# A streaming-encoder layer on eight cores: unit 0 prepared among the own tiles, the attention's softmax inside the levels of units 0 and 1

## The chip, the cores and the metric

The kernel runs on all eight NeuronCores of one Trainium2 chip, cores 0 to 3 on one die and 4 to 7 on the other. Each core computes 128 of the 1024 positions and no core waits for another. The time of a run is that of the slowest core, in device microseconds (us); the metric is the median over runs. A profiled execution adds a trace of every core. Five engines work side by side, each on its own queue in order: TensorE (PE, and PEld for its weight loads), VectorE (DVE), ScalarE (ACT), GpSimd (POOL) and SyncE (SP), which issues the transfers.

## The reference

One layer: RMS norm and modulation, one combined input projection, two mixers side by side, an output projection, then a gated convolutional feed-forward part. Cut to what matters here:

```python
proj = h @ w_in0
q, k, v, rest = split(proj)              # attention part, recurrence part
# sliding window of two chunks of 64 positions, with a sink per head
s  = einsum(q, k_window) * HEAD_DIM ** -0.5
m  = maximum(max(s), sink)
pe = exp(s - m)
o  = (pe / (sum(pe) + exp(sink - m))) @ v_window      # s, m, exps, normed, o_mm below
# recurrence (RWKV-7), per head, state 64 x 64
state = state * w_t + (state @ a_t) b_t + v_t k_t ;  y_t = state @ r_t
x = x + g1 * (concat(rwkv_out, attn_out) @ w_out)
x = x + g2 * conv_ffn(modulate(rms_norm(x)))
```

q and k are RMS-normed per head before the scores.

## The kernel before

Each core holds a frame of 1024 positions that ends with its own 128 and computes the recurrence over the whole frame, so that nothing is exchanged. The frame is cut into two halves of 512, the eight heads into four pairs: eight units, and unit `it` is pair `it // 2`, half `it % 2`. Within a unit the recurrence is solved in chunks of 64 positions. The steps of one unit, by the names in the code:

- `decay_sum`, `decays`, `k_scaled`, `squares`, `squares_low`, `kk_sum`, `kk_norm`, `kk_unit`, `scaled`: the decays, the normed key and their products (DVE, ACT, a small sum on PE, POOL's `scaled`).
- `am_mm` multiplies the pairs within chunks, `within` masks them (DVE), POOL adds the identity; `turn` and `turned` transpose the operands through PSUM bank 7; `lt_mm` and `l_turned` transpose the matrix that is to be inverted.
- five levels (`NLEV`): in each, `double` multiplies on PE, `joint` masks on DVE (L882) and `rt_evac` copies on ACT (L470), for two groups g. Then `inverse` (DVE, L851), a correction (`miss`, `fix`), and `w_mm`.
- the chain over the eight chunks of the unit before (`chain_u`, `chain_s`, DVE's `state`, L844) runs spread over the levels of the next unit. Unit 0 has no such chain in its levels; unit 1 carries that of unit 0.

Ahead of unit 0 stand the "own tiles": eleven projections that are needed for the core's own positions alone (`own_tile`, weights through a ring of six slots `wring`, loaded by SP in twos): 0 and 1 are k and v, 2 to 5 are q, 6 (`G_TILE`) is the gate, 7 to 10 (`R_TILE` + i) are the four parts of r. `own_copy` and `own_mix` bring them out of PSUM. Among them stand the four low-rank products of units 0 and 1 (`lora`, `lora_out`).

The attention works on three chunks e: `s_qk(e)` makes scores, DVE copies them to `sb_s` and takes maxima (L799 to L812), ACT takes twelve exponentials in all (L448), DVE's `normed` divides (L819 to L823), `p_turn` transposes (PE, L1260), `probs_turned` copies (ACT, L456), `o_mm` multiplies by v and `attended` copies the result (DVE, L827). Before, the scores are made among the last own tiles, `normed` stands between the four `within` of unit 0, and `p_turn` and `o_mm` stand on PE before and behind the first `lt_mm`, ahead of unit 0's first `turn`. `am_mm` of unit 0 waits until all scores are copied, and unit 0's first blocks wait until all outputs are.

The order of everything is written out by hand in each engine's program and held together by semaphores; each engine takes its own list in order. Every matmul helper records line 1117, so the groups of TensorE are told apart by tiles.

## Time and profile before

| | |
|---|---|
| median of 3 runs | 629.05 us (628.96 to 652.59) |
| the profiled execution | 626.78 us |
| its span on the slowest core (6) | 625.0 us |
| spans of the other cores | 605.1 to 624.6 us |
| mean granted TensorE clock, core 6 and core 0 | 0.948 and 0.990 |
| busy on core 6: PE, DVE, ACT, POOL | 577.3, 422.9, 299.1, 179.3 us |

Everything below is from core 6 unless another core is named. Times in the trace count from the start of the core's span. A granted clock of 1.00 is 2.4 GHz, 0.50 is 1.2 GHz. The busy time of an engine says how long it had an instruction in hand; which of them sets the pace in a stretch is read from that stretch alone.

### The profile page before, as it was taken

To read this page: it belongs to the slowest core of one execution; us is meant where nothing else is said; L and a number is where in the kernel's file an instruction comes from. 1 tells how busy PE (TensorE), PEld (TensorE's weight loads), DVE (VectorE), ACT (ScalarE), POOL (GpSimd) and SP (SyncE) were. 2 spreads that over 40 slices of the span, in tenths; PEclk is the share of its full clock that TensorE was granted. 3 is DMA by queue.
4 is the path that set the end of the run, shared out by engine and by line. 5 is a ranking of instruction groups with operands and counts; after the bars stand their busy time and mean duration, and the time that the engine had idled before them with its cause. 6 is when DMAs were issued, how large, how long until landed. Compare 5 with 4: busy or idle time off the path is not lost.

```text
span 625.0 us, 10891 instructions; the slowest of 8 cores (605.1 to 625.0 us)
## 1 busy us (share of the span) xinstructions
PE 577.3 (92%) x4183; PEld 500.5 (80%) x4183; DVE 422.9 (68%) x842; ACT 299.1 (48%) x539; POOL 179.3 (29%) x140
## 2 busy tenths in 40 slices
PE   0799999999858999999999999999998899999996
PEld 0588888889746788878887888888877899999995
DVE  1899878764597666956695857873531557777775
ACT  4566212123745765767467665734421633333332
POOL 0301213110146443423434151612000163443441
PEclk9999999999968999999999999999999988888887
DMA  8996789754200010000100010002041799999100
GB/s 237 346 341 208 201 276 323 253 192 173 98 1 0 10 69 2 0 11 9 60 2 2 1 68 3 1 2 102 2 148 55 245 335 341 344 347 353 55 2 34
DMA packets 16546, 82.03 MB, mean 131 GB/s; under 512 B 1648, under 2 KB 2416, under 8 KB 13680
## 3 DMA queue, kind: packets, MB, share of 16 engines
q1 hardware_dynamic: 16496, 81.34, 38.7%
q8 instruction: 34, 0.56, 0.4%
q14 instruction: 16, 0.13, 0.1%
HBM read 80.81 MB, written 0.52 MB: 130 GB/s over the span
## 4 chain that ended last, share of the span: by engine, by line
PE 78%; DVE 9%; ACT 4%; DMA 3%; SPq 2%; issue 2%; DVEq 0%; ACTq 0%
PE ps L1117 75%; DMA adas<-adaw 3%; PE ps L1199 2%; DVE sh L844 1%; PE ps L1390 1%; DVE Lm L896 1%; DVE Tr L899 1%; SPq L264 1%; DVE km L736 1%; DVE Km L897 1%; SPq L276 1%; ACT L563 1%; DVE XR L851 1%; ACT XR L470 1%; SPq L258 0%
## 5 line engine op out<-in xcount | busy, mean ns | idle before, releaser
L1117 PEld LDWEIGHTS ps<-h,slot 128*128 128x128 f32 x704 | 96.0, 217 | 3.5 <-issue 1.7
L1117 PE MATMUL ps<-h,slot 128*128 128x130 f32 x704 | 96.4, 304 | 1.5 <-DVE h L1002 1.5
L1111 POOL TENSOR_TENSOR dlo<-slot,dhi 128x1024 fp32r<-128x1024 f32 x22 | 52.0, 2366 | 133.5 <-ACT dhi L603 133.5
L650 DVE SCALAR_TENSOR_TENSOR junk<-adat,cond 128x1024 f32<-128x1024 f32 x40 | 65.0, 1624 | 13.8 <-DMA adat<-adaw 11.6
L844 DVE SCALAR_TENSOR_TENSOR sh<-sh,pend,ps 64x64 f32<-64x64 f32 x128 | 35.7, 279 | 41.4 <-PE ps L1117 39.3
L470 ACT ACTIVATE XR<-ps 128x512 fp32r<-128x512 f32 x80 | 47.6, 597 | 33.1 <-PE ps L1117 32.6
L882 DVE TENSOR_TENSOR Pm<-ps,con 128x256 fp32r<-128x256 f32 x80 | 33.3, 422 | 37.7 <-PE ps L1117 36.7
L1117 PE MATMUL ps<-XR,Pm 128*128 128x256 f32 x320 | 55.2, 295 | 0.0
L1093 POOL TENSOR_TENSOR Tr<-Tr,con 128x256 fp32r<-128x256 f32 x32 | 23.4, 731 | 106.5 <-DVE Tr L899 106.5
L1046 POOL TENSOR_TENSOR wlo<-wraw,whi 128x1024 fp32r<-128x1024 f32 x9 | 22.8, 2539 | 97.5 <-ACT whi L348 97.5
L1030 DVE TENSOR_TENSOR alo<-gu,ahi 128x128 fp32r<-128x128 f32 x22 | 45.4, 2063 | 0.8
L608 ACT ACTIVATE gu<-ps,vec 128x128 f32<-128x128 f32 x44 | 17.8, 454 | 57.6 <-PE ps L1117 57.6
L1117 PE MATMUL ps<-HI,whi 128*128 128x512 f32 x144 | 44.9, 392 | 0.0
L1117 PE MATMUL ps<-LO,whi 128*128 128x512 f32 x144 | 44.4, 390 | 0.0
L1117 PE MATMUL ps<-HI,wlo 128*128 128x512 f32 x144 | 44.4, 389 | 0.0
L1117 PEld LDWEIGHTS ps<-XR,Pm 128*128 128x128 f32 x320 | 43.0, 190 | 1.6 <-issue 1.6
L1117 PE MATMUL ps<-Pm,XR 128*128 128x128 f32 x256 | 41.1, 283 | 2.3 <-ACT XR L470 1.5
L1117 PEld LDWEIGHTS ps<-Pm,XR 128*128 128x128 f32 x256 | 33.6, 191 | 8.0 <-issue 5.4
L1018 DVE SCALAR_TENSOR_TENSOR gu<-ps,vec,gu 128x128 f32<-128x128 f32 x44 | 15.3, 347 | 32.3 <-ACT gu L608 32.3
L461 ACT ACTIVATE vu<-ps 64x128 f32<-64x128 f32 x64 | 17.5, 273 | 40.4 <-PE ps L1117 38.9
L348 ACT ACTIVATE whi<-wraw 128x1024 fp32r<-128x1024 f32 x9 | 9.4, 1057 | 50.1 <-DMA wraw<-wpre 50.1
L1117 PEld LDWEIGHTS ps<-HI,wlo 128*128 128x128 f32 x144 | 27.0, 188 | 5.7
(237 smaller groups left out, 1298.5 us busy)
## 6 DMA issues: line engine op xcount, KB each, us to landing
slot<-wffn SPq DMA_DIRECT2D x22, 1536.0 KB, 20.4
adat<-adaw SPq DMA_DIRECT2D x40, 512.0 KB, 7.2
wring<-wown SPq DMA_DIRECT2D x5, 1024.0 KB, 6.9
wraw<-wpre SPq DMA_DIRECT2D x9, 512.0 KB, 6.2
X<-xF SPq DMA_DIRECT2D x4, 1024.0 KB, 12.5
...
wo<-wout SPq DMA_DIRECT2D x4, 1024.0 KB, 4.9
...
```

The source lines that it names most:

```text
L461: act.activation(vu[ip % 2][HALVES[1], c, :], ps[HALVES[1], 6, 0:P], ACT.Copy).then_inc(sem("u"), 1)
L470: act.activation(Rt[:, G4[g], :], pairs(g)[:, :, 1, :], ACT.Copy).then_inc(sem("rt"), 1)
L608: act.activation(gu[:, 2 * (f % 2) + p, :], ps[:, f % 4, p * TOK + HALO:(p + 1) * TOK], ACT.Identity, bias=vec[:, c + 3:c + 4], scale=vec[ ...
L650: dve.scalar_tensor_tensor(out=junk[:, :], in0=adat[:, n % 4, :], scalar=1.0, in1=cond[:, :], op0=ALU.mult, op1=ALU.mult, accum_out=mod[:, ...
L844: dve.scalar_tensor_tensor(out=sh[d, c + 1, d], in0=sh[d, c, d], scalar=pend[ip % 3][d, c:c + 1], in1=ps[d, 6, 2 * P + d.start:2 * P + d.s ...
L882: dve.tensor_tensor(firsts(Pm[lev][:, G4[g], :], lev), firsts(quad(4 + g), lev), firsts(bc(cm(C_LEV + lev), 4), lev), ALU.mult).then_inc(s ...
L1018: step(dve.scalar_tensor_tensor(out=g, in0=u[:, 1:OWN + 1], scalar=vec[:, c + 1:c + 2], in1=g, op0=ALU.mult, op1=ALU.add))
L1030: dve.tensor_tensor(alo[:, f % 3, :], gu[:, 2 * (f % 2), :], ahi[:, f % 3, :].bitcast(F32), ALU.subtract).then_inc(sem("act_made"), 1)
L1046: pool.tensor_tensor(wlo[n % 3][:, :], wraw[n % 3][:, :], whi[n % 3][:, :].bitcast(F32), ALU.subtract).then_inc(sem("wlo_made"), 1)
L1093: pool.tensor_tensor(Tr[par][:, qs, :], Tr[par][:, qs, :].bitcast(F32), bc(ident, 2), ALU.add).then_inc(sem("t0"), 1)
L1111: pool.tensor_tensor(dlo[:, f % 4, :], slots[f % RING][:, 2 * D:], dhi[:, f % 4, :].bitcast(F32), ALU.subtract).then_inc(sem("dlo"), 1)
L1117: return pe.matmul(dst, lhsT, rhs, start=start, stop=stop, skip_group_check=True)
```

## The change

Unit 0's preparation is moved up among the own tiles. On PE the gate tile follows tile 3 and the low-rank products, then tiles 4, the key sum of unit 0, 5 and 7; the norm of q and k comes behind those. `am_mm` of unit 0 waits for the key's norm and the copy of v instead of the scores. The last two own tiles and all scores stand behind `am_mm`, the scores in banks 4 to 7. On ACT and DVE the square, the norm and the own mixes follow that order. The maxima of chunk 0 stay ahead of unit 0's levels; the rest of the softmax goes into the levels: `exps` (a half chunk each) and `maxima`, `normed`, `p_turn`, `probs_turned`, `o_mm` and `attended` for chunk 0 in unit 0, and for chunks 1 and 2 in unit 1, apart from the maxima, which are all taken in unit 0. `k_scaled(1)`, `lora_split(1)` and `kk_unit(1)` go deeper into unit 0's levels, and so does the clearing of the state `sh`. On POOL `scaled(0)` stands ahead of the staging copies. `sb_s`, `pt`, `vna` and `sm` get other places in SBUF, the exponentials overwrite the scores, and `pt` has one buffer instead of two.

```diff
-asq, asd, stg, sb_s, pt = row(12, 0, 36, ("asq", [P, 4 * QW + KW]), ("asd", [P, 4 * QW + KW]), ("stg", [P, QCH, 4 * CH]), ("sb_s", [P, QCH, 4, P]), ("pt", [P, 2, 4, P]))
-pe_ = at("pe_", 12, [P, QCH, 4, P])
-vna, sm = row(33, 0, 36, ("vna", [P, QCH, P]), ("sm", [P, QCH, 5, 4]))
+asq, asd, stg = row(12, 0, 23, ("asq", [P, 4 * QW + KW]), ("asd", [P, 4 * QW + KW]), ("stg", [P, QCH, 4 * CH]))
+sb_s, pt = at("sb_s", 132, [P, QCH, 4, P]), at("pt", 144, [P, 4, P])
...
-S_BANK = (4, 0, 2)
-P_BANK = (6, 4, 5)
+OWN_ORDER = (0, 1, 2, 3, 6, 4, 5, 7, 8, 9, 10)
+S_PLACE = ((4, 0), (6, 0), (4, 2 * P))
+P_BANK = (6, 7, 7)
...
+def own_made(m):
+    return OWN_ORDER.index(m) + 1
...
     act.activation(pl[0:2 * DL, :], pl[0:2 * DL, :], ACT.Tanh).then_inc(sem("lora_in"), 1)
-    for m in range(G_TILE):
+    squares(0)
+    for m in range(4):
         own_copy(m)
...
-    act.wait_ge(sem("pads"), 3)
-    act.wait_ge(sem("own_copied"), G_TILE)
-    act.activation(asq[:, :], aqk[:, :], ACT.Square).then_inc(sem("qsq"), 1)
     for n in range(4):
         lora_out(n // 2, n % 2, bank=n)
-    squares(0)
     own_mix(G_TILE)
     act.wait_ge(sem("own_mixed"), 1)
     act.activation(gl[0:GL, :], gl[0:GL, :], ACT.Sigmoid).then_inc(sem("lora_in"), 1)
     act.preload_act_table_set(LOGS)
+    decays(0)
+    own_copy(4)
+    kk_norm(0, bank=2)
+    own_copy(5)
+    act.wait_ge(sem("pads"), 3)
+    act.wait_ge(sem("own_copied"), G_TILE)
+    act.activation(asq[:, :], aqk[:, :], ACT.Square).then_inc(sem("qsq"), 1)
+    own_mix(R_TILE)
...
-    kk_norm(0, bank=2)
-    decays(0)
-    own_mix(R_TILE)
-    own_mix(R_TILE + 1)
-    for e in range(QCH):
+    for i in range(1, NJ):
+        own_mix(R_TILE + i)
+    def exps(e, half):
...
         act.wait_ge(sem("s_nmax"), e + 1)
-        act.wait_ge(sem("qn"), 2)
-        for g in range(4):
-            act.activation(pe_[:, e, g, :], sb_s[:, e, g, :], ACT.Exp, bias=sm[:, e, 1, g:g + 1],
+        for g in (2 * half, 2 * half + 1):
...
-        act.activation(sm[:, e, 4, :], sm[:, e, 2, :], ACT.Exp).then_inc(sem("sink_exp"), 1)
-        if e < 2:
-            own_mix(R_TILE + 2 + e)
+        if half:
+            act.activation(sm[:, e, 4, :], sm[:, e, 2, :], ACT.Exp).then_inc(sem("sink_exp"), 1)
...
-        need(act, "o_mm", e - 1)
-        act.activation(pt[:, e % 2, :, :].rearrange("p a b -> p (a b)"), ps[:, P_BANK[e], :], ACT.Copy).then_inc(sem("pt"), 1)
+        need(act, "o_mm", e)
+        act.activation(pt[:, :, :].rearrange("p a b -> p (a b)"), ps[:, P_BANK[e], :], ACT.Copy).then_inc(sem("pt"), 1)
...
-        if it == 0:
-            for e in range(QCH):
-                probs_turned(e)
...
+        if it == 1:
+            exps(1, 0)
...
+            if it == 0 and lev == 1:
+                exps(0, 1)
             for g in range(2 if lev < NLEV - 1 else 0):
                 rt_evac(it, lev + 1, g)
+            if (it, lev) in ((0, 2), (1, 1), (1, 3)):
+                probs_turned(it + (lev == 3))
...
+            if it == 0 and lev == 0:
+                exps(0, 0)
+            if it == 1 and lev < 3:
+                exps(1 + (lev > 0), (1, 0, 1)[lev])
...
     lora_split(0)
+    squares_low(0)
     decay_sum(0)
     k_scaled(0)
     own_mix(G_TILE)
-    squares_low(0)
+    kk_unit(0)
+    own_mix(R_TILE)
...
-    own_mix(R_TILE)
     own_mix(R_TILE + 1)
-    for e in range(QCH):
...
         dve.tensor_scalar(sm[:, e, 1, :], sm[:, e, 0, :], -1.0, None, ALU.mult).then_inc(sem("s_nmax"), 1)
-        if e == 0:
-            kk_unit(0)
-        if e == 1:
-            own_mix(R_TILE + 2)
...
-        if it == 0:
-            own_mix(R_TILE + 3)
-            normed(0)
...
         if it == 0:
-            normed(1)
+            own_mix(R_TILE + 2)
...
-        if it == 0:
-            normed(2)
...
         if it == 0:
+            own_mix(R_TILE + 3)
             for e in range(QCH):
-                attended(e)
+                scores(e)
             squares_low(1)
-            dve.wait_ge(sem("ada_used"), NADA - KT)
-            step(dve.memset(sh[:, :, :], 0.0))
-            done()
+            maxima(0)
...
+        if nxt and it:
             k_scaled(it + 1)
-        if not par and it + 2 < NU:
+        if it and not par and it + 2 < NU:
             lora_split(j + 1)
...
+            if (it, lev) in ((0, 2), (1, 1), (1, 3)):
+                normed(it + (lev == 3))
...
+            if it == 0 and lev == 0:
+                k_scaled(1)
+            if it == 0 and lev == 1:
+                lora_split(1)
+            if it == 0 and lev in (3, 4):
+                maxima(lev - 2)
+            if (it, lev) in ((0, 3), (1, 2), (1, 4)):
+                attended(it + (lev == 4))
+            if nxt and lev == (0 if it else 1):
                 kk_unit(it + 1)
+            if it == 0 and lev == 4:
+                dve.wait_ge(sem("ada_used"), NADA - KT)
+                step(dve.memset(sh[:, :, :], 0.0))
+                done()
...
+    scaled(0)
     pool.wait_ge(sem("qn"), 2)
     for e in range(QCH):
         pool.tensor_copy(stg[:, e, :].rearrange("p (t s) -> p t s", s=CH), qs[:, :, e * CH:(e + 1) * CH]).then_inc(sem("staged"), 1)
-    scaled(0)
...
-            pool.wait_ge(sem("o_ev"), QCH)
+            pool.wait_ge(sem("s_qk"), QCH)
...
-    for m in range(G_TILE):
+    for m in range(4):
         own_tile(m)
     pe.wait_ge(sem("mixed"), NPRE)
+    pe.wait_ge(sem("con_in"), 16)
     for n in range(4):
         lora(n // 2, n % 2, bank=n)
     own_tile(G_TILE)
+    own_tile(4)
+    pe.wait_ge(sem("lora_ev"), 4)
+    kk_sum(0, bank=2)
+    own_tile(5)
+    own_tile(R_TILE)
     pe.wait_ge(sem("qsq"), 1)
...
-    pe.wait_ge(sem("lora_ev"), 4)
     for e in range(QCH):
         last = pe.transpose(ps[:, V_BANK, e * P:(e + 1) * P], av[:, e * CH:e * CH + P], ident)
     last.then_inc(sem("v_mm"), 1)
-    kk_sum(0, bank=2)
-    own_tile(R_TILE)
     own_tile(R_TILE + 1)
-    pe.wait_ge(sem("qn"), 2)
...
+        b, c = S_PLACE[e]
+        pe.wait_ge(sem("qn"), 2)
         pe.wait_ge(sem("staged"), e + 1)
-        if e == QCH - 1:
-            pe.wait_ge(sem("vn"), 1)
-            pe.wait_ge(sem("nrm"), 1)
+        if e == 1:
+            pe.wait_ge(sem("own_mixed"), NOWN - G_TILE)
+        if e == 2:
+            pe.wait_ge(sem("s_ev"), 1)
...
-    s_qk(0)
-    s_qk(1)
-    own_tile(R_TILE + 2)
-    s_qk(2)
-    own_tile(R_TILE + 3)
...
         pe.wait_ge(sem("probs"), e + 1)
+        if e == 1:
+            pe.wait_ge(sem("aro"), 2)
+        need(pe, "o_ev", e)
         for g in range(4):
-            last = pe.transpose(ps[:, P_BANK[e], g * P:(g + 1) * P], pe_[:, e, g, :], ident)
...
+            pe.wait_ge(sem("o_ev"), 1)
...
-                pe.wait_ge(sem("s_ev"), QCH)
+                pe.wait_ge(sem("nrm"), 1)
+                pe.wait_ge(sem("vn"), 1)
...
-                pe.wait_ge(sem("o_ev"), QCH)
+                pe.wait_ge(sem("s_ev"), QCH)
...
+            need(pe, "o_ev", QCH if it > 1 else 0)
...
         if it == 0:
-            pe.wait_ge(sem("own_mixed"), NOWN - G_TILE)
-            for e in range(QCH):
-                p_turn(e)
-        if it == 0:
+            own_tile(R_TILE + 2)
+            own_tile(R_TILE + 3)
+            s_qk(0)
+            s_qk(1)
             lt_mm(0)
-            for e in range(QCH):
-                o_mm(e)
+            s_qk(2)
+            pe.wait_ge(sem("s_ev"), QCH)
...
+            if (it, lev) in ((0, 2), (1, 1), (1, 3)):
+                p_turn(it + (lev == 3))
+            if (it, lev) in ((0, 3), (1, 2), (1, 4)):
+                o_mm(it + (lev == 4))
```

`scores(e)` is the score copy alone, `maxima(e)` what followed it in the loop of before.

## Rows read from the trace of the kernel before

**Rows 1.** The page of the slowest core, its head.

```profile
span 625.0 us, 10891 instructions; the slowest of 8 cores (605.1 to 625.0 us)
```

**Rows 2.** Busy time by stretch: stretch, its length, engines' busy us (instructions), PEclk, DMA.

```profile
157.20:168.40 11.20, 9.33 (x67) 7.43 (x65) 5.34 (x9) 10.60 (x17) 0.68 (x2) 1.00 0.33 109
174.00:176.00 2.00, 0.06 (x1) 0.00 (x0) 1.93 (x4) 0.00 (x0) 1.92 (x2) 1.00 0.00 0
177.90:190.40 12.50, 8.95 (x61) 5.71 (x61) 9.99 (x29) 6.12 (x21) 3.89 (x5) 0.50 0.01 1
198.60:210.70 12.10, 10.63 (x80) 9.40 (x79) 7.62 (x15) 10.50 (x18) 7.35 (x7) 1.00 0.04 12
227.30:242.70 15.40, 15.13 (x125) 13.31 (x124) 8.05 (x24) 8.53 (x17) 6.25 (x6) 1.00 0.20 70
```

**Rows 3.** Timeline, own tiles: start, us, engine, line, operation, count, [idle before, releaser].

```profile
149.84 7.83 SPq L293 DMA_DIRECT2D wring<-wown  x3
...
153.35 0.28 ACT L412 ACTIVATE aqk<-ps 128x130 f32<-128x130 f32 x1 [1.51 <-PE ps L1117]
...
156.81 0.50 PE L1117 MATMUL ps<-plr,lwhi 64*128 64x512 f32 x2
```

**Rows 4.** Transfers issued from 149 to 151 us: count, KB, us to landing.

```profile
wring<-wown SPq DMA_DIRECT2D x1, 1024.0 KB, 5.6
```

**Rows 5.** Timeline from 164 to 180 us, the norm, scores and pair products.

```profile
164.00 1.11 ACT L332 ACTIVATE asd<-ps,vec 128x1024 f32<-128x1024 f32 x1
...
167.57 0.55 DVE L794 COPY vna<-ps 128x384 f32<-128x384 f32 x1
...
169.35 2.07 PE L1117 MATMUL ps<-X,wring 128*128 128x132 f32 x16
...
174.99 1.91 POOL L1072 TENSOR_TENSOR khb<-kb,pb 128x1024 f32<-128x1024 f32 x1
175.04 1.89 DVE L812 TENSOR_SCALAR sm<-sm 128x4 f32<-128x4 f32 x1
...
177.92 1.99 PE L1117 MATMUL ps<-kb,ar 64*64 64x128 f32 x32 [3.86 <-DVE sb_s L799]
```

**Rows 6.** Groups by line and shape, 165 to 200 us: busy us, mean ns | idle before.

```profile
L448 ACT ACTIVATE pe__109<-sb_s,sm 128x128 f32<-128x128 f32 x12 | 4.7, 390 | 6.0 <-DVE sm L812 6.0
...
L806 DVE TENSOR_REDUCE sm<-sb_s 128x4 f32<-128x512 f32 x3 | 2.1, 686 | 0.1
...
L1117 PE MATMUL ps<-aqk,stg 64*128 64x128 f32 x24 | 1.9, 288 | 0.9 <-POOL stg L1085 0.9
...
L896 DVE TENSOR_TENSOR Lm<-ps,con 128x256 f32<-128x256 f32 x4 | 1.7, 418 | 0.0
...
L943 DVE MEMSET sh<- 128x1152 f32 x1 | 1.0, 1018 | 0.2 <-issue 0.2
```

**Rows 7.** Timeline of core 0, 188 to 196 us, TensorE at full granted clock.

```profile
188.33 0.65 PE L1117 MATMUL ps<-pt,vna 128*64 128x256 f32 x4 [0.33 <-ACT pt L456]
188.91 0.33 PE L1199 MATMUL ps<-con,pkv 128*128 128x128 f32 x1
...
195.53 0.40 PE L1117 MATMUL ps<-klo,blk_r 128*128 128x512 f32 x1
```

**Rows 8.** Timeline of core 6, unit 0 from its first turn, into unit 1.

```profile
190.37 0.33 PE L1199 MATMUL ps<-con,pkv 128*128 128x128 f32 x1
...
195.88 2.37 DVE L718 TENSOR_TENSOR lwlo<-lw,lwhi 128x128 fp32r<-128x128 f32 x1
...
210.71 1.29 DVE L851 TENSOR_TENSOR XR<-ps,con 128x512 fp32r<-128x512 f32 x2 [1.43 <-PE ps L1117]
...
218.32 0.66 PE L1390 MATMUL ps<-con,Lm 128*128 128x128 f32 x4
...
233.95 0.59 DVE L844 SCALAR_TENSOR_TENSOR sh<-sh,pend,ps 64x64 f32<-64x64 f32 x2 [0.32 <-PE ps L1117]
...
234.15 0.69 PE L1117 MATMUL ps<-XR,Pm 128*128 128x256 f32 x4
```

More of the change, by code:

```diff
@@ L185, in build @@
             ("vu0", [P, NCH, P]), ("vu1", [P, NCH, P]), ("wd0", [P, NCP, 3, P]))
-        sh, aro, Y, G1, G2, mix = row(138, 0, 156, ("sh", [P, NCH + 1, P]), ("aro", [P, 2, QCH, CH]), ("Y", [P, NJ, TOK]),
-            ("G1", [P, NJ, TOK]), ("G2", [P, NJ, TOK]), ("mix", [P, KT, TOK]))
+        sh, aro, Y, G1, G2, mix, vna, sm = row(138, 0, 155.9375, ("sh", [P, NCH + 1, P]), ("aro", [P, 2, QCH, CH]), ("Y", [P, NJ, TOK]),
+            ("G1", [P, NJ, TOK]), ("G2", [P, NJ, TOK]), ("mix", [P, KT, TOK]), ("vna", [P, QCH, P]), ("sm", [P, QCH, 5, 4]))
         wd1 = at("wd1", 132, [P, NCP, 3, P])
@@ L410, in own_copy @@
                 dst = (aqk[:, 4 * QW:], av[:, :])[m] if m < 2 else aqk[:, (m - 2) * QW + QW - TOK:(m - 1) * QW]
-                act.wait_ge(sem("own_mm"), m + 1)
+                act.wait_ge(sem("own_mm"), own_made(m))
                 act.activation(dst, ps[:, OWN_BANK[m], 0:KW if m < 2 else TOK], ACT.Copy).then_inc(sem("own_copied"), 1)
@@ L794, in _, with scores, maxima @@
             dve.tensor_copy(vna[:, :, :], ps[:, V_BANK, 0:QCH * P].rearrange("p (a b) -> p a b", b=P)).then_inc(sem("vn"), 1)
-            own_mix(R_TILE)
             own_mix(R_TILE + 1)
-            for e in range(QCH):
+            def scores(e):
+                b, c = S_PLACE[e]
                 dve.wait_ge(sem("s_qk"), e + 1)
                 dve.tensor_copy(sb_s[:, e, :, :].rearrange("p (g a) b -> p g (a b)", g=2),
-                                ps[:, S_BANK[e]:S_BANK[e] + 2, 0:256]).then_inc(sem("s_ev"), 1)
+                                ps[:, b:b + 2, c:c + 256]).then_inc(sem("s_ev"), 1)
+            def maxima(e):
                 dve.wait_ge(sem("s_ev"), e + 1)
@@ L1265, in o_mm @@
                 for g in range(2):
-                    last = mm(ps[HALVES[g], P_BANK[e], 0:256], vna[:, e, HALVES[g]], pt[:, e % 2, 2 * g:2 * g + 2, :].rearrange("p a b -> p (a b)"))
+                    last = mm(ps[HALVES[g], P_BANK[e], 0:256], vna[:, e, HALVES[g]], pt[:, 2 * g:2 * g + 2, :].rearrange("p a b -> p (a b)"))
                 last.then_inc(sem("o_mm"), 1)
```

11 lines of the change are left out of this document (6 added, 5 removed).

## The prediction

> **What bounds the kernel now.** I read the page first: a span of 625.0 us on the slowest core, in which TensorE is busy almost throughout [rows 1]. Then busy time by stretch on that core [rows 2], which shows where it is not. From 174 to 176 us TensorE works 0.06 of 2.00 us at the full granted clock; from 177.9 to 190.4 the granted clock is 0.50, that is the lower level of 1.2 GHz, and VectorE is busy 9.99 of 12.50 us. That is the softmax of the sliding window standing ahead of unit 0 of the recurrence. The levels of unit 0 (198.6 to 210.7) and unit 1 (227.3 to 242.7) are different: TensorE 10.63 of 12.10 and 15.13 of 15.40 us. So the change takes work out of a stretch that VectorE bounds and puts it into two stretches, of which the second has no TensorE time to spare. The timelines then give the instants [rows 3, 5, 7, 8].
>
> **The start of unit 0.** Tile 3 of the own tiles ends at about 153.3 us (its copy starts at 153.35), and the four low-rank products take 156.81 to some 158.0 before, 1.2 us [rows 3]. They now follow tile 3 and end at 154.5. Next stands the gate tile (6), whose load SP issues at 149.84 as before, because it waits for two finished tiles [rows 3]; it lands 5.6 us later [rows 4], at 155.4. TensorE waits 0.9 us that it didn't wait before. SP's last own load waits for six tiles, 1.7 us later than now, and is wanted only after 170: nothing. A tile takes 1.8 us (2.07 us busy, the next ones overlapping [rows 5]), so tile 6 is done at 157.2.
>
> From there ScalarE is the string, since its queue is in order: gate mix, sigmoid, table load, decays, the norm of unit 0, two copies, then the square of q and k. Before, it was busy 10.60 us from 157.2 to 168.4 [rows 2]. Out of that I take the four sigmoids and two squares of 512 columns, at half of the 1.11 us that 1024 columns take, some 3.6, and the two passes of the q norm, 2.2 [rows 5], which come later: 4.8 are left. With two copies of 0.28 [rows 3] and 1.1 for the turn through VectorE and hand-overs it is 6.5, so the square ends at 163.7, far later than now. TensorE's sum is four passes of 512 columns, 1.6 to 1.9 by the 0.40 of one [rows 7]. From the logarithm of the norm to the end of the v copy passed 4.1 us (164.00 to 168.12 [rows 5]). The pair products of unit 0, which wait for that copy, start at 170.0 instead of 177.92 [rows 5]. POOL's products for unit 0 stand ahead of the staging copies now; three of them follow VectorE's kk at about 164 and take at most 1.9 us each [rows 5], so the copies, wanted behind 170, lose nothing.
>
> Behind that start VectorE sets the pace: first half of the pair products 0.6, kk of unit 1 0.5, twelve masking operations at 0.33 from start to start (0.42 busy [rows 6]) 4.0, two own mixes 0.7, hand-overs 0.3: 176.1. TensorE's own tiles 9 and 10 (3.6 us) end at 174.8 beneath it. Then three score copies of 512 columns (0.69 each, as the reduction of that width) with the 0.6 us of score products between them [rows 6]: the last is out at 179.1. TensorE's new wait for all three holds unit 0's turns and everything behind them. The first turn starts at 179.1 against 190.4 [rows 8]: **11.2 us earlier**.
>
> **Unit 0 from its first turn to its inverse.** Before 20.3 us (190.37 to 210.71 [rows 8]): 8.2 to the first doubling, 12.1 in the levels. The first part shortens to 7.0: on core 0, whose clock was back at full, TensorE was through with the key sum of unit 1 7.0 us after its first turn (188.91 to 195.93 [rows 7]); then it waited for VectorE, whose low-rank split had taken 2.37 us beside POOL [rows 8], and that split and the scaled key now come later. The levels get those two (2.1 us), one normalisation of probabilities (0.69 for the product, 0.4 for two small ones), the maxima of the second chunk (0.7 for the add, 0.69 [rows 6], four small ones 0.6) and one output copy (0.4): 5.6 us for VectorE, which idles 4.5 of 12.1 there [rows 2]. At best 1.1 us is left over; at worst, where none fits a gap, 5.6. ScalarE gets 1.75 of exponentials (0.39 each, twelve in all [rows 6], plus sums) and 0.6 of copy, with 1.6 idle. I take 3.3, the middle, since both queues are nearly full. Net: 7.0 + 12.1 + 3.3 against 20.3, **2.0 us lost** (−0.1 to 4.4).
>
> **Behind the inverse** VectorE now does the maxima of the third chunk (1.1) and the clearing of the state (1.02 [rows 6]) before unit 2's kk, and ScalarE's squares and then the turned inverse wait for that. Of these 2.1 us a part hides where ScalarE waits for TensorE in any case; I take **1.3 lost** (0 to 2.1). Two exponentials stand ahead of unit 1's turned tiles on ScalarE: **0.85 lost** (0 to 1.0).
>
> **Unit 1's levels** are full on TensorE [rows 2], so what enters counts whole: four transposes at 0.53 (0.66 busy for four of that shape [rows 8]) and the two output products at 0.58 (0.65 busy at full clock, 188.33 to 188.91 [rows 7]), two chunks: 2.2. And they wait: in level 1 the state update ends at 234.54 and TensorE's level at 234.8 [rows 8]; the normalisation can start only behind the update and takes 1.1, so the transposes wait some 1.0, and as much in level 3. With 2.0 of waits it is **4.2 lost**; without any 2.2, with twice as long 6.2. The staging of unit 2 is not touched: the output copies fall into VectorE's idle time (7.35 of 15.40 us).
>
> **Free edits.** Buffers moved and scores in other banks cost nothing as such. POOL's five clears wait for the score products instead of the attention outputs and are still ahead of the levels.
>
> **Sum.** 11.2 − 2.0 − 1.3 − 0.85 − 4.2 = 2.85 us gained. The profiled execution took 626.78 us (span 625.0), which becomes 623.9; the median of the runs, 629.05, stands 2.3 above that, so I predict **626 us**. Unit 2 and all behind it shift as one piece, as TensorE is full there.
>
> **Rivals.** *The gaps take it all.* Unit 0's levels lose only the 1.1 (minus the 1.3 of the earlier doubling), the exponentials hide, and unit 1 pays the 2.2 alone: 11.2 + 0.1 − 1.3 − 2.2 = 7.8, 621 us. For it: VectorE's 4.5 and 7.35 idle us. Against: both queues are in order and each level hands over four times.
>
> *VectorE blocked beside POOL (slower).* POOL is busy 7.35 of 12.1 us in unit 0's levels [rows 2], and the moved work is just the kind that stood still beside it: the negation of 4 columns took 1.89 us, starting 0.05 behind POOL's 1.91 us product and ending with it [rows 5]; the low-rank split took 2.37 [rows 8]. Each such stop costs up to 1.9, some 1.7 more than the operation. Four stops beyond those in my sum (key, split, normalisation, maxima) cost 6.8: 4 us slower, 633. It decides from two stops on (2.85 / 1.7). Against: operations that read PSUM kept 0.4 us beside POOL. The Trainium skill, "SBUF — State Buffer", section "SBUF: two separate sides", says that VectorE and GpSimd share one pair of ports as an exclusive lock, whichever starts first holding it for its whole instruction; the row of the negation agrees.
>
> *The clock falls anyway.* It fell when TensorE had stood nearly still from 174 to 177.9 [rows 2, 5]. My schedule's longest pause is 2 us (168 to 170). If it falls for 170 to 187, pair products (1.99 us at half clock [rows 5], 0.9 more), the two tiles (3.6 more, 1.2 of it hidden), score products (1.0) and turns (1.2 on core 6 against core 0) cost 5.5: 631.5.
>
> *Unit 0 does not start earlier*, because the string on ScalarE is longer than I have it: without the 7.9 at the pair products the gain is 3.3 and the losses 8.35: 634.
>
> **How the numbers follow.** Forecast (623 to 629) 0.50; gaps 0.17; blocked VectorE 0.17; clock 0.10; no earlier start 0.04; anything else 0.02. The range reaches from the gaps case with its waits at nothing (619) to the blocked case (633). About 2%, 12.6 us, is what can be told from no change. Faster than that would need the whole 11.2 and more, 0.04; slower than that several rivals together, 0.03; within it 0.93. Most of the chance lies on the faster side of zero, but small.
>
> **What would show it.** Pair products of unit 0 at about 170 and its first turn at 179 on the core that answers; granted clock 1.00 throughout 165 to 200; unit 0's turn to inverse 21 to 24 us; unit 1's levels 19 to 20 us with TensorE waiting for probabilities twice. Wrong would be: ScalarE's square of q and k well behind 164, VectorE operations of 2 us in the levels, or a first turn behind 185.

## The result and the profile after

The changed kernel took 640.56 us (median of four runs) where the kernel before took 629.0: the ratio is 1.0175, with a 95% interval of 1.0135 to 1.0214. Run again on another chip, beside the kernel before, it took 624.11 against 611.6 us, ratio 1.0200 (1.0174 to 1.0226). The forecast was 626 us, 0.995 of the kernel before; the change is about 2% slower. From the pair products of unit 2 to the end every core takes 360.7 to 361.3 us at full clock and 377 to 378 where the feed-forward part was granted 0.81, in both kernels alike, and the chips differ in that; so times of different chips are compared as ratios only, and the difference of the kernels lies ahead of unit 2.

The page's head of the changed kernel answers to [rows 1]; the kernel's own time in that execution was 640.52 us:

```profile
span 638.7 us, 10905 instructions; the slowest of 8 cores (616.2 to 638.7 us)
```

Four instants of each core's timeline cut the stretch ahead of unit 2 into stages: the first own tile of TensorE, the first turn of unit 0, the first addition of the inverse of a unit, the first pair product of the next one. Means over the eight cores, in us (least and greatest in brackets):

| stage | before | change forecast | changed | difference |
|---|---|---|---|---|
| first own tile to first turn of unit 0 | 47.2 (47.0 to 47.7) | -11.2 | 37.1 (35.9 to 38.2) | -10.1 |
| first turn to inverse of unit 0 | 19.5 (19.1 to 20.7) | +2.0 | 28.6 (27.3 to 28.9) | +9.1 |
| inverse to pair products of unit 1 | 4.7 | +1.3 | 7.6 (6.1 to 8.6) | +2.9 |
| pair products to inverse of unit 1 | 27.3 | +0.85 + 4.2 | 38.0 (37.7 to 39.0) | +10.7 |

Most of the earlier start is there. The two stretches of levels cost 20 us where 7 were forecast. The timeline of core 6 of the changed kernel shows where (start, us, engine, line, operation, count, [idle before, releaser]; POOL is GpSimd, DVE VectorE, PE TensorE):

```profile
168.63 1.99 PE L1137 MATMUL ps<-kb,ar 64*64 64x128 f32 x32 [2.17 <-DVE vna L808]
...
179.36 0.33 PE L1219 MATMUL ps<-con,pkv 128*128 128x128 f32 x1 [0.79 <-DVE sb_s L813]
...
194.76 1.18 POOL L1089 TENSOR_TENSOR ar<-kk,pb 128x512 f32<-128x512 f32 x1 [2.13 <-DVE t L756]
194.80 1.23 DVE L771 TENSOR_SCALAR G<-gg,vec 128x130 f32<-128x130 f32 x1
...
195.95 1.38 DVE L773 SCALAR_TENSOR_TENSOR G<-bon,vec,gg 128x130 f32<-128x130 f32 x1
...
197.25 0.41 DVE L893 TENSOR_TENSOR Pm<-ps,con 128x256 fp32r<-128x256 f32 x1
197.25 1.91 POOL L1092 TENSOR_TENSOR khb<-kb,pb 128x1024 f32<-128x1024 f32 x1
...
197.58 1.60 DVE L830 TENSOR_TENSOR sm<-sm 128x4 f32<-128x4 f32 x1
...
199.42 0.81 DVE L834 TENSOR_TENSOR sb_s<-sb_s,sm 128x512 f32<-128x512 f32 x1
...
200.29 1.12 PE L1278 MATMUL ps<-con,sb_s 128*128 128x128 f32 x4 [3.79 <-DVE sb_s L834]
...
208.21 0.69 DVE L862 TENSOR_TENSOR XR<-ps,con 128x512 fp32r<-128x512 f32 x1 [0.98 <-PE ps L1137]
...
235.48 1.91 POOL L1092 TENSOR_TENSOR khb<-kb,pb 128x1024 f32<-128x1024 f32 x1
235.66 2.27 DVE L834 TENSOR_TENSOR sb_s<-sb_s,sm 128x512 f32<-128x512 f32 x1
...
237.99 1.11 PE L1278 MATMUL ps<-con,sb_s 128*128 128x128 f32 x4 [3.56 <-DVE sb_s L834]
...
248.69 0.16 DVE L830 TENSOR_TENSOR sm<-sm 128x4 f32<-128x4 f32 x1
...
249.10 0.69 DVE L834 TENSOR_TENSOR sb_s<-sb_s,sm 128x512 f32<-128x512 f32 x1
...
249.85 0.66 PE L1278 MATMUL ps<-con,sb_s 128*128 128x128 f32 x4 [0.90 <-DVE sb_s L834]
```

Read it from top to bottom. Pair products at 168.63 and first turn at 179.36 stand where 170 and 179.1 were forecast; before, they stood at 177.92 and 190.37 [rows 5, 8]. In level 2 of unit 0 VectorE's scaling of the gate (L771) starts 0.04 us behind GpSimd's product of kk (L1089) and ends with it. The sum of four columns that opens the first normalisation (L830) starts behind GpSimd's product of 1024 columns (L1092) and takes 1.60 us; the same line takes 0.16 us for chunk 2, when GpSimd is through. TensorE, whose queue is in order, stands 3.79 us ahead of the turn of the probabilities (L1278). In unit 1 the same two engines meet again, the product of the probabilities (L834) takes 2.27 us instead of 0.69, and TensorE stands 3.56 us. Chunk 2 meets nothing and TensorE waits 0.90, close to the 1.0 that the forecast had for each chunk of unit 1.

The second half of the loss is in busy time by stretch on the same core (stretch, its length, busy us of PE, PEld, DVE, ACT and POOL with instructions, granted clock, DMA), which answers to [rows 2]:

```profile
168.00:172.00 4.00, 3.37 (x38) 3.07 (x39) 3.31 (x10) 0.00 (x0) 2.04 (x4) 0.58 0.00 0
172.00:182.00 10.00, 7.01 (x64) 5.80 (x62) 7.30 (x17) 3.50 (x7) 6.51 (x8) 1.00 0.00 0
182.30:185.70 3.40, 3.31 (x16) 3.34 (x17) 0.43 (x1) 1.28 (x2) 2.17 (x2) 0.50 0.00 0
187.80:196.50 8.70, 7.24 (x55) 6.34 (x53) 6.80 (x15) 8.59 (x23) 3.15 (x3) 1.00 0.00 0
196.50:200.30 3.80, 0.01 (x2) 0.02 (x1) 3.73 (x6) 0.51 (x2) 3.72 (x5) 0.88 0.10 35
200.30:209.00 8.70, 8.70 (x35) 6.84 (x35) 3.32 (x10) 3.17 (x5) 0.53 (x1) 0.50 0.01 2
234.40:238.00 3.60, 0.04 (x2) 0.01 (x1) 3.50 (x4) 0.60 (x1) 3.52 (x4) 0.85 0.01 2
238.00:247.00 9.00, 9.00 (x42) 7.39 (x43) 2.22 (x6) 4.31 (x13) 0.54 (x1) 0.50 0.01 2
```

The granted clock dips to a mean of 0.58 behind the wait for v, is 1.00 from 172 to 182, and 0.50 (1.2 instead of 2.4 GHz) from 182.3 to 185.7, in the turns of unit 0. It is 1.00 in the first levels, up to the wait for the probabilities, and 0.50 for 8.70 us behind it, in which TensorE is busy for 8.70 us: a stretch where TensorE sets the pace now has half its clock. Before, the same levels ran at 1.00 throughout [rows 2]; its half clock lay from 177.9 to 190.4, where VectorE set the pace. The half clock in the turns costs about 1.5 us of unit 0: core 0, which was at 1.00 there, took 27.3 us from first turn to inverse, the seven others 28.8 to 28.9. What made it fall there is not shown.

### The profile page after: what moved, and what is told of

It is laid out like the page before. It is cut to its first block, busy times and chain, and to the rows that moved or that the text cites. A ratio compares the mean times of both kernels' runs of the same rounds, so it can differ in the third digit from the quotient of the medians.

```text
span 638.7 us, 10905 instructions; the slowest of 8 cores (616.2 to 638.7 us)
## 1 busy us (share of the span) xinstructions
PE 585.5 (92%) x4183; PEld 508.0 (80%) x4183; DVE 417.4 (65%) x842; ACT 299.5 (47%) x539; POOL 180.9 (28%) x140
## 4 chain that ended last, share of the span: by engine, by line
PE 78%; DVE 9%; DMA 4%; ACT 4%; issue 3%; SPq 2%; DVEq 0%; ACTq 0%
PE ps L1137 74%; DMA adas<-adaw 3%; PE ps L1219 2%; DVE sh L855 1%; PE ps L1410 1%; DVE Lm L907 1%; SPq L268 1%; DVE Tr L910 1%; DMA wring<-wown 1%; DVE km L748 1%; DVE Km L908 1%; DVE sb_s L834 1%; SPq L280 1%; SPq L262 1%; DVE sm L830 0%
## 5 line engine op out<-in xcount | busy, mean ns | idle before, releaser
L662 DVE SCALAR_TENSOR_TENSOR junk<-adat,cond 128x1024 f32<-128x1024 f32 x40 | 59.0, 1474 | 18.9 <-DMA adat<-adaw 16.9
L893 DVE TENSOR_TENSOR Pm<-ps,con 128x256 fp32r<-128x256 f32 x80 | 33.6, 423 | 46.4 <-PE ps L1137 45.3
L1137 PE MATMUL ps<-XR,Pm 128*128 128x256 f32 x320 | 58.0, 306 | 0.0
L1137 PEld LDWEIGHTS ps<-XR,Pm 128*128 128x128 f32 x320 | 45.5, 200 | 2.0 <-issue 2.0
L1137 PE MATMUL ps<-Pm,XR 128*128 128x128 f32 x256 | 42.9, 292 | 2.3 <-ACT XR L475 1.5
L1137 PEld LDWEIGHTS ps<-Pm,XR 128*128 128x128 f32 x256 | 35.4, 200 | 7.9 <-issue 6.2
L1038 DVE SCALAR_TENSOR_TENSOR gu<-ps,vec,gu 128x128 f32<-128x128 f32 x44 | 15.2, 346 | 32.2 <-ACT gu L620 32.2
L1137 PEld LDWEIGHTS ps<-LO,whi 128*128 128x128 f32 x144 | 27.0, 188 | 5.8
```

The source lines that it names most:

```text
L662: dve.scalar_tensor_tensor(out=junk[:, :], in0=adat[:, n % 4, :], scalar=1.0, in1=cond[:, :], op0=ALU.mult, op1=ALU.mult, accum_out=mod[:, ...
L893: dve.tensor_tensor(firsts(Pm[lev][:, G4[g], :], lev), firsts(quad(4 + g), lev), firsts(bc(cm(C_LEV + lev), 4), lev), ALU.mult).then_inc(s ...
L1038: step(dve.scalar_tensor_tensor(out=g, in0=u[:, 1:OWN + 1], scalar=vec[:, c + 1:c + 2], in1=g, op0=ALU.mult, op1=ALU.add))
L1137: return pe.matmul(dst, lhsT, rhs, start=start, stop=stop, skip_group_check=True)
```

## The experiments

**The theory**: VectorE's normalisations stand beside GpSimd's products for the next unit and are stopped by them; TensorE stands behind them in its queue; and behind each wait it is granted half its clock, where it has no time to spare. **The rivals**: VectorE's queue is simply too long there, whatever GpSimd does; the clock falls there whatever TensorE does; the loss lies elsewhere, in the earlier start or behind. Expectations given as times are on the scale of the first chip, where the kernel before takes 629 us; on the chips of the experiments it takes 611.2 to 611.8, so results are given as ratios to the kernel before on the same chip, with 95% intervals. Where a difference of two ratios is given in us, it is times 611.6, and it often spans two chips. The stages are those of the table above, and one more, from unit 1's inverse to the pair products of unit 2; means over the eight cores of the profiled execution, in us (the row of the kernel before is from the first chip):

| kernel | ratio | to first turn | to inverse 0 | to pair products 1 | to inverse 1 | to pair products 2 |
|---|---|---|---|---|---|---|
| before | 1 | 47.2 | 19.5 | 4.7 | 27.3 | 4.4 |
| changed, again | 1.0200 | 36.5 | 28.2 | 7.0 | 38.0 | 4.4 |
| GpSimd behind the probabilities | 1.0015 | 36.9 | 22.8 | 5.9 | 32.4 | 4.4 |
| waits filled | 1.0058 | 36.9 | 25.0 | 5.9 | 34.6 | 4.4 |
| products left out | 0.9937 | 37.0 | 22.1 | 7.2 | 28.0 | 4.4 |
| turn a level later | 1.0096 | 36.8 | 26.5 | 7.3 | 32.4 | 5.1 |
| both (GpSimd behind, turn later) | 0.9995 | 37.4 | 23.0 | 6.1 | 30.5 | 5.5 |
| both, filled | 0.9973 | 36.4 | 22.9 | 6.2 | 29.8 | 5.5 |
| both, moved | 0.9890 | 37.2 | 21.6 | 4.7 | 29.0 | 5.5 |
| both, moved, filled | 0.9887 | 36.3 | 21.3 | 4.7 | 29.0 | 5.5 |
| both, moved, without GpSimd's wait | 1.0138 | 37.3 | 26.7 | 8.1 | 33.0 | 5.1 |

### The changed kernel again, beside the others

> The changed kernel as it is, beside the others of this set, so that all of them stand against the same runs of the kernel before. Theory: 1.014 to 1.022 of the kernel before; TensorE's waits for the probabilities of chunks 0 and 1 at 3.5 to 3.9 us each, the granted clock at 0.50 for 8 us or more behind each of them on most cores. Rival (part of the loss came from a die held at a lower clock towards the end): 1.005 or less here.

Ratio 1.0200 (1.0174 to 1.0226). So the first chip's lower clock towards the end is no part of the loss, and all of it is ahead of unit 2. The waits and the half clock behind them are there again.

### GpSimd's products behind the probabilities

```diff
                 need(pool, "ar_mm", 2 * j)
+                need(pool, "probs", it if it < 3 else 0)
                 pool.tensor_tensor(kb[:, :, 0, :], ...
```

> GpSimd's scaled products for units 1 and 2 wait until the probabilities of chunks 0 and 1 are made; nothing else differs from the changed kernel. Theory (VectorE's normalisations are stopped beside those products, TensorE stands behind them, and after the stop the granted clock falls): the four-column sum of each normalisation is back at 0.15 to 0.2 us instead of 1.60 and 1.24, TensorE's waits for the probabilities shrink from 3.79 and 3.56 us to 1.2 or less, the granted clock stays 1.00 through the levels of units 0 and 1, unit 0 takes 21 to 23 us from first turn to inverse instead of 28.85, unit 1's levels 19 to 21 instead of 26.5, and the time is 625 to 630 us. Rival (VectorE's own queue is too long there, whatever GpSimd does): the waits stay above 2.5 us and the time at 636 to 641. Rival (the clock falls in these stretches whether TensorE stands or not): waits shrink, the clock still shows 0.50 for some 10 us in each, the time is 633 to 637.

Ratio 1.0015 (1.0003 to 1.0027): one wait on an engine off the critical path gives back 0.0185, or 11.3 us. Timeline of core 1 of this kernel:

```profile
194.19 0.15 DVE L830 TENSOR_TENSOR sm<-sm 128x4 f32<-128x4 f32 x1
...
194.59 0.69 DVE L834 TENSOR_TENSOR sb_s<-sb_s,sm 128x512 f32<-128x512 f32 x1
...
195.33 0.66 PE L1279 MATMUL ps<-con,sb_s 128*128 128x128 f32 x4 [0.25 <-DVE sb_s L834]
195.45 1.28 POOL L1088 TENSOR_TENSOR kb<-km,pinv 128x512 f32<-128x512 f32 x1 [10.23 <-DVE sb_s L834]
...
199.25 1.92 POOL L1093 TENSOR_TENSOR khb<-kb,pb 128x1024 f32<-128x1024 f32 x1
199.30 1.89 DVE L827 TENSOR_SCALAR sm<-sm 128x4 f32<-128x4 f32 x1
...
201.91 1.16 PE L1138 MATMUL ps<-XR,Lm 128*128 128x128 f32 x8 [1.04 <-DVE XR L862]
...
230.35 0.66 PE L1279 MATMUL ps<-con,sb_s 128*128 128x128 f32 x4 [0.90 <-DVE sb_s L834]
```

The normalisation is back at 0.15 and 0.69 us, the waits at 0.25 and 0.90. VectorE's queue is as long as it was, so that rival falls. The gate's two operations take 0.28 and 0.35 us here, so what the stops add in the changed kernel can be summed: 0.95 and 1.03 for those two, 1.45 and 0.12 for the normalisation, 3.55 in all, which is what TensorE's wait loses (3.79 to 0.25). In unit 1 it is 1.08 (1.24 for 0.16) and 1.58, 2.66 in all, against 3.56 to 0.90. But GpSimd's products, later now, meet the maxima of chunk 1: the negation of four columns (L827) takes 1.89 us beside L1093, and TensorE waits 1.04 for the inverse. That is the pattern of [rows 5] in a new place, and the kernel is still no faster than before. The expectation that the clock stays at 1.00 missed in part: six cores had half clock in the turns of unit 0, and five had it for 3.4 to 6.8 us at the start of unit 1 (core 1 from 208.5 to 215.3). Unit 1 took 31.5 us to its inverse on the three cores without that, 32.3 to 32.4 with 3.4 us of it, and 33.8 with 6.8.

### TensorE's waits filled with useless work

```diff
+                if e < 2:
+                    for n in range(4):
+                        mm(ps[:, P_BANK[e], :], ident, con[:, C_LEV * P:(C_LEV + 4) * P])
                 pe.wait_ge(sem("probs"), e + 1)
```

> Ahead of the turn of the probabilities of chunks 0 and 1 TensorE does four useless products of 512 columns, about 3.2 us at the full clock, in place of standing still; VectorE and GpSimd are as in the changed kernel. Theory: VectorE's normalisations are still stopped (sum of four columns 1.2 to 1.6 us, product 0.8 to 2.3), what is left of TensorE's waits is under 1 us, the granted clock stays 1.00, and only what half clock cost comes back: turn to inverse of unit 0 about 24.5 us, unit 1's levels about 22, the time 630 to 633. Rival (the clock falls there whatever TensorE does): 0.50 in both stretches as before and 640 to 643 us.

Ratio 1.0058 (1.0037 to 1.0078), 8.7 us less than the changed kernel. Timeline of core 1, then the stretch from 196 to 212 us on core 1 of the changed kernel run again and of this one:

```profile
196.70 3.70 PE L1137 MATMUL ps<-con 128*128 128x512 f32 x8
...
197.87 1.60 DVE L830 TENSOR_TENSOR sm<-sm 128x4 f32<-128x4 f32 x1
...
200.58 0.66 PE L1281 MATMUL ps<-con,sb_s 128*128 128x128 f32 x4 [0.17 <-DVE sb_s L834]
```

```profile
196.00:212.00 16.00, 12.21 (x52) 9.07 (x51) 10.25 (x22) 4.86 (x9) 4.75 (x5) 0.68 0.03 9
```

```profile
196.00:212.00 16.00, 14.27 (x93) 9.45 (x92) 13.12 (x28) 7.88 (x15) 5.04 (x6) 1.00 0.04 10
```

VectorE is stopped as before (1.60 us) and TensorE does nothing useful in the meantime; only the clock stays at 1.00 in these levels. So of the 11.3 us half clock is worth about 8.7, and the stops the other 2.6, less what the first experiment loses anew beside chunk 1's maxima. By the stages it is 7.3 and 4.5 of 11.8 us, so the split is known only roughly; the clock is the larger part either way. The rival that the clock falls whatever TensorE does falls.

### The products of the probabilities left out

```diff
-                dve.wait_ge(sem("o_mm"), e + 1)
-                dve.tensor_copy(mix[:, 0:4, t0:t1], ...
+                dve.memset(mix[:, 0:4, t0:t1], 0.0).then_inc(sem("o_ev"), 1)
...
-                    if (it, lev) in ((0, 2), (1, 1), (1, 3)):
-                        normed(it + (lev == 3))
...
-                        p_turn(it + (lev == 3))
...
-                        o_mm(it + (lev == 4))
...
-                        probs_turned(it + (lev == 3))
```

(The attended part of the sum is set to zero, so this kernel does not compute the layer.)

> The three normalisations, the turns of the probabilities, their copies and the output products are left out of the levels (the attended part of the sum is set to zero); the earlier start, the scores, maxima and exponentials stay. Theory (the whole loss lies in the waits that these steps bring into the levels): unit 0 takes 18 to 20 us from first turn to inverse, unit 1's levels 16 to 17, the clock stays 1.00, the time is 617 to 622 us, below the kernel before, which shows that the earlier start is worth what was forecast. Rival (the loss lies outside the two levels, in the earlier start itself or behind unit 2): the time stays above 630.

Ratio 0.9937 (0.9919 to 0.9955), a gain, so the loss is not in the earlier start itself. But 617 to 622 of 629 would have been 0.981 to 0.989: this expectation missed. Unit 1 is near what it was (28.0 against 27.3), but unit 0 takes 22.1 us to its inverse instead of 18 to 20, and the way to the next pair products 7.2 instead of 4.7. Part of that is the clock: on four cores half clock came in or behind the levels all the same, for 13.7 us, and on six it came in the turns. That the rest of what was moved (key, low-rank split, maxima, clearing) costs the remainder is only argued here; the maxima and the clearing are tested further below. The stretch from 200 to 204 us, core 0 and then core 1 of this kernel:

```profile
200.00:204.00 4.00, 4.00 (x13) 2.48 (x12) 2.64 (x8) 0.98 (x3) 0.11 (x1) 0.50 0.02 4
...
200.00:204.00 4.00, 4.00 (x25) 3.06 (x25) 3.65 (x13) 1.84 (x3) 0.49 (x1) 1.00 0.01 4
```

### The turn a level later, GpSimd untouched

```diff
-                    if (it, lev) in ((0, 2), (1, 1), (1, 3)):
-                        normed(it + (lev == 3))
                     if lev < NLEV - 1:
                         joint(lev + 1, 1)
+                        if (it, lev) in ((0, 2), (1, 1), (1, 3)):
+                            normed(it + (lev == 3))
...
+                    if (it, lev) in ((0, 3), (1, 2), (1, 4)):
+                        p_turn(it + (lev == 4))
                     double(lev, 1)
                     rows_of_pair(lev)
-                    if (it, lev) in ((0, 2), (1, 1), (1, 3)):
-                        p_turn(it + (lev == 3))
```

(ScalarE's copy of the turned probabilities moves with it.)

> VectorE normalises behind the masking of the next level's second half instead of ahead of it, and TensorE turns the probabilities behind the first half of the next level; GpSimd is untouched. Theory: the normalisations still stand beside GpSimd's products (sums of four columns near 1 us or more), but TensorE has about 1.5 us of work in front of the wait, so its waits come to 1 to 2.5 us, the clock falls in part, the time is 630 to 638. Rival (only the order in VectorE's queue counts): waits under 0.5 us, operations of VectorE at 0.15 and 0.7 us, the time 624 to 628.

Ratio 1.0096 (1.0072 to 1.0119), as the theory had it. On core 6 the sum of four columns takes 1.28 us and the product of chunk 1's probabilities 2.27, TensorE waits 1.21 and 1.40 us in unit 0 and 1.64 in unit 1. Order alone takes half of the loss away, not its cause. Half clock still came on every core behind these waits.

### Both: GpSimd behind the probabilities, the turn later

> GpSimd's products wait for the probabilities (as in the first experiment) and TensorE turns the probabilities only behind the first half of the next level (as in the fourth). Theory (what the first experiment left are three waits of TensorE, 0.25, 0.90 and 0.90 us, which work in front of them covers): waits for probabilities under 0.3 us in sum, unit 1 from its pair products to its inverse 28.5 to 30.5 us instead of 31.5 to 33.8, the time 1.5 to 3 us less than the first experiment, 0.994 to 0.999 of the kernel before. Rival (VectorE's queue is now what the levels wait for, so a wait only moves to the masked blocks): no gain over the first experiment, 1.000 to 1.003.

Ratio 0.9995 (0.9981 to 1.0009), 1.2 us less than GpSimd's wait alone, below the 1.5 to 3 expected. Unit 1 gained 1.9 us to its inverse (30.5 against 32.4), but 1.1 of that is only put off: the output product of chunk 2 now stands behind the inverse, and from there to unit 2's pair products it takes 5.5 us instead of 4.4. Unit 0 gained nothing, and core 1's timeline has why:

```profile
199.78 1.92 POOL L1095 TENSOR_TENSOR khb<-kb,pb 128x1024 f32<-128x1024 f32 x1
199.84 1.89 DVE L829 TENSOR_SCALAR sm<-sm 128x4 f32<-128x4 f32 x1
...
202.44 1.16 PE L1140 MATMUL ps<-XR,Lm 128*128 128x128 f32 x8 [1.40 <-DVE XR L864]
```

The same meeting once more: the maxima of chunk 1 stand on VectorE ahead of the inverse, beside GpSimd's largest product. Behind it seven cores had half clock for 6.8 to 10.2 us.

### The same, with the wait for v filled

```diff
+                        for n in range(0 if half else 5):
+                            mm(ps[:, 0, 0:256], ident, con[:, C_LEV * P:(C_LEV + 2) * P])
                         pe.wait_ge(sem("nrm"), 1)
```

> As the kernel with both edits, and TensorE does five useless products of 256 columns, about 2 us, while it waits for the copy of v ahead of the pair products of unit 0. Theory (the wait of 2.17 us there costs the clock for some microseconds on every core): the granted clock stays 1.00 from 165 to 185 us, pair products to first doubling 15.5 to 16.5 us instead of 17.5, 1 to 1.6 us less than without, 0.991 to 0.997 of the kernel before. Rival (VectorE sets the pace there, so half clock is hidden): no difference to the kernel without the filling.

Ratio 0.9973 (0.9960 to 0.9986), 1.3 us less than without. Between 164 and 188 us seven cores showed some half clock without the filling, four with it, and those four only in the turns. From the pair products to the first turn every core took 9.1 us with the filling and 9.1 to 10.8 without: the wait for v (2.17 us on core 6 of the changed kernel) does cost the clock for a few microseconds, which the forecast had as a rival, but it is a small item. The clock did not stay at 1.00 to 185 us on every core, as had been expected.

### The kernel before, filled

```diff
+                        pe.wait_ge(sem("s_ev"), 1)
+                        for n in range(0 if half else 4):
+                            mm(ps[:, 4, :], ident, con[:, C_LEV * P:(C_LEV + 4) * P])
                         pe.wait_ge(sem("s_ev"), QCH)
...
+                for n in range(0 if e else 3):
+                    mm(ps[:, 4, :], ident, con[:, C_LEV * P:(C_LEV + 4) * P])
                 pe.wait_ge(sem("probs"), e + 1)
```

> The kernel before, with useless products of 512 columns on TensorE in its two longest waits ahead of unit 0 (four in the wait for the scores, 3.86 us, three in the wait for the first probabilities, 2.36 us). Theory (the chain there is VectorE's and ScalarE's softmax, so half clock for 10 us costs the kernel before little): clock 1.00 through 176 to 200 us, 1 to 3 us less, 0.995 to 0.999. Rival (half clock costs TensorE's work of that stretch in full): 5 us less, 0.992 or below. A third case, the useless products stand in the way of the first half: the same time or up to 2 us more.

Two comparable runs took 609.71 and 611.55 us, against a median of 611.6 for the kernel before; too few for a ratio. In the stages of the first, pair products to first turn is 2.0 us shorter (10.0 against 12.0), but the start up to the pair products is 0.7 longer and unit 0 up to its inverse 0.9, which leaves 0.4. The rival of 5 us falls; whether it is 2 us or nothing stays open. From 176 to 188 us on core 1, the kernel before and then this one:

```profile
176.00:188.00 12.00, 5.10 (x48) 3.89 (x48) 11.69 (x30) 5.98 (x23) 3.92 (x5) 0.64 0.01 1
```

```profile
176.00:188.00 12.00, 9.10 (x59) 4.54 (x58) 11.62 (x29) 5.92 (x23) 4.59 (x5) 1.00 0.00 1
```

VectorE is busy 11.69 and 11.62 of 12.00 us either way. The kernel before had its half clock where it cost at most some 2 us; the changed kernel has it where TensorE sets the pace.

### Maxima and clearing moved

```diff
                 if nxt:
                     decay_sum(it + 1)
+                if it == 0:
+                    maxima(1)
+                    dve.wait_ge(sem("ada_used"), NADA - KT)
+                    step(dve.memset(sh[:, :, :], 0.0))
+                    done()
...
-                    if it == 0 and lev in (3, 4):
-                        maxima(lev - 2)
+                    if it == 1 and lev == 0:
+                        maxima(2)
```

(The clearing at level 4 of unit 0 goes; GpSimd's wait and the later turn stay.)

> As the kernel with both edits (products of GpSimd behind the probabilities, turns a level later), and VectorE clears the state and does the maxima of chunk 1 in its idle time ahead of unit 0's levels, those of chunk 2 in level 0 of unit 1, instead of at the end of unit 0. Theory (in that kernel the 4-column negation of chunk 1's maxima still takes 1.89 us beside GpSimd's delayed product, TensorE waits 1.40 us for the inverse behind it, and the 2 us of work ahead of unit 2's key hold the pair products of unit 1 back): the negation at 0.16 us, inverse to pair products of unit 1 4.7 us instead of 5.9, first turn to inverse 21 to 22.5, and 1.5 to 3 us less, 0.994 to 0.998 of the kernel before. Rival (the moved work now delays the first masked blocks of unit 0): first turn to first doubling longer by a microsecond or more, no gain, 0.999 to 1.002.

> The same with the five useless products of TensorE in its wait for the copy of v. Theory: the granted clock stays 1.00 from 165 us to the end of unit 1 on most cores, the fastest kernel of this study, 0.991 to 0.996 of the kernel before. Rival as for the run beside it: 0.997 or more.

Ratio 0.9890 (0.9862 to 0.9918) without useless work, 0.9887 (0.9867 to 0.9908) with it: no difference that these runs can tell, though from the pair products to the first turn the filling still takes 0.6 us off. The expectation of a clock at 1.00 from 165 us to the end of unit 1 on most cores missed: with the filling it held on three of eight, and the others had half clock in the turns, where it costs 1.5 us and more (21.7 to 22.8 us from first turn to inverse, against 20.2 on the three). Both are faster than the kernel before by 1.1% and than the changed one by 3%, more than expected. Core 1 of the kernel without filling, timeline and then two stretches:

```profile
200.36 0.15 DVE L832 TENSOR_TENSOR sm<-sm 128x4 f32<-128x4 f32 x1
...
200.76 0.69 DVE L836 TENSOR_TENSOR sb_s<-sb_s,sm 128x512 f32<-128x512 f32 x1
...
201.63 1.29 POOL L1091 TENSOR_TENSOR kb<-km,pinv 128x512 f32<-128x512 f32 x1 [10.38 <-DVE sb_s L836]
```

```profile
196.00:212.00 16.00, 15.18 (x128) 12.18 (x128) 10.87 (x27) 13.03 (x27) 6.98 (x7) 1.00 0.03 10
232.00:252.00 20.00, 19.16 (x184) 16.05 (x182) 15.85 (x40) 12.41 (x30) 7.88 (x9) 1.00 0.01 2
```

The normalisation stands clear of GpSimd's products, the clock is 1.00 in both units' levels, the way from unit 0's inverse to the next pair products is 4.7 us again, and unit 1 takes 29.0 against 27.3, with 5.5 against 4.4 behind it.

### The same without GpSimd's wait

```diff
                 need(pool, "ar_mm", 2 * j)
-                need(pool, "probs", it if it < 3 else 0)
```

> The best kernel so far (turns a level later, maxima and clearing moved out of the end of unit 0) with the one added wait of GpSimd taken out again, so that its products for the next unit stand where the change put VectorE's normalisations. Theory (the shared stop is the cause, whatever the rest of the order is): sums of four columns or the probabilities' product again 1 us or more beside those products, TensorE's waits for masked blocks or probabilities of 1.5 to 3 us in units 0 and 1 with half clock behind them on most cores, 8 us or more slower than with the wait, 1.003 to 1.012 of the kernel before. Rival (once the order of VectorE's and TensorE's queues is right, GpSimd's place is of no matter): 0.989 to 0.994.

Ratio 1.0138 (1.0115 to 1.0161), 15.2 us more than with it, a little more than expected. Timeline of core 0:

```profile
194.72 1.19 POOL L1092 TENSOR_TENSOR ar<-kk,pb 128x512 f32<-128x512 f32 x1 [2.12 <-DVE t L758]
...
194.77 1.23 DVE L773 TENSOR_SCALAR G<-gg,vec 128x130 f32<-128x130 f32 x1
...
197.22 1.92 POOL L1095 TENSOR_TENSOR khb<-kb,pb 128x1024 f32<-128x1024 f32 x1
...
197.69 0.66 PE L1140 MATMUL ps<-Pm,XR 128*128 128x128 f32 x4 [1.23 <-DVE Pm L895]
...
197.88 1.27 DVE L832 TENSOR_TENSOR sm<-sm 128x4 f32<-128x4 f32 x1
...
200.27 1.11 PE L1281 MATMUL ps<-con,sb_s 128*128 128x128 f32 x4 [1.40 <-DVE sb_s L836]
```

In unit 0 the waits are 1.23 and 1.40 us, no single one long (2.02 in unit 1), and half clock still followed on every core, for some 17 us on seven of them. With the rest of the order at its best, the place of GpSimd's four products alone decides between 1.1% faster and 1.4% slower.

## Why the prediction was wrong, step by step

- **The start** nearly held, in part by luck: on core 6 the pair products stand at 168.63 (170.0 forecast) and the first turn at 179.36 (179.1), 11.0 us earlier, but the way between them took 10.7 us where 9.1 were forecast. Over the eight cores the gain is 10.1 us. The missing 1.1 is mostly half clock behind the wait for v: with that wait filled every core took the forecast 9.1 between the two.
- **Unit 0 from turn to inverse** is the step that failed first: 2.0 us forecast (to 4.4), 9.1 measured. Its term counted each moved operation at its undisturbed time, 0.69 and 0.4 us for the normalisation, and asked only whether VectorE had idle time for it. In those levels GpSimd makes the next unit's products for 7.35 of 12.10 us [rows 2], and the normalisation came to stand beside them: its operations took 1.60 and 0.81, with the gate's two at 1.23 and 1.38 ahead of them (0.28 and 0.35 undisturbed). With GpSimd held back the step is 3.3 us, with the maxima moved as well 2.1.
- **"Granted clock 1.00 throughout 165 to 200"** and then on was taken for the sum. The rival that has the clock fall was priced from the one long pause of the schedule (168 to 170); the pauses that decided did not exist in the schedule and came from the other rival. Each rival had its own price, 633 and 631.5. They act in series: stopped VectorE, then a standing TensorE, then half clock in the stretch that TensorE bounds. The waits filled with work show the last link to be the largest (8.7 against 2.6 us by the ratios, 7.3 against 4.5 by the stages). The clock rival's own case, half clock from 170 to 187 for 5.5 us, came about in part: about 1 us between pair products and first turn, and 1.5 in the turns on most cores.
- **Behind the inverse**: 1.3 us forecast, 1.2 measured where the clock held (5.9 against 4.7 us). On cores where half clock lasted into it, 3.9.
- **Unit 1's levels** with the exponentials ahead: 5.05 us forecast, 10.7 measured, for the same cause as in unit 0. The terms themselves were good: waits of 0.90 us for each chunk, forecast 1.0, are in the first experiment and in chunk 2 of the changed kernel, and with GpSimd held back the stage grew by 5.1 (4.2 on the cores without half clock in it). Later turns and moved maxima bring that down to 1.7, and 1.1 more behind the inverse: of the 5.05 some 2 were a matter of order, not a price of the move.
- **The rival of VectorE blocked beside GpSimd** had the right mechanism and point of decision. Of the four operations that it named only the normalisation was stopped in the changed kernel, in both units, and the gate's two with it; key, split and maxima took 0.68, 0.29 and 0.16 us. Its price for the stops, 6.8 us, is near the 6.2 that TensorE's waits lost when GpSimd was held back; what the clock did behind them was left out. The Trainium skill, "SBUF — State Buffer", section "SBUF: two separate sides", has the pair of ports as an exclusive lock, for VectorE operations with two operands in SBUF against GpSimd operations that read SBUF among others. The trace of the changed kernel agrees in both directions: beside GpSimd's product L1092 the masking with one operand in PSUM (L893, at 197.25) took 0.41 us, the sum with both in SBUF behind it (L830) 1.60 instead of 0.15.
- **Even undisturbed the sum was too favourable**: with GpSimd held back the ratio is 1.0015, not 0.995. In the means over the cores 0.8 us of that is the start (10.4 instead of 11.2) and 1.3 unit 0 up to its inverse (3.3 instead of 2.0), where the maxima stood beside GpSimd's later products and six cores had half clock in the turns (23.1 to 23.2 us there, 21.7 on the two others). The rest is not settled.
